# Output stage from products of rounded parts, and token units placed singly between the links of a chunk inverse

## The diff under test

In the output stage the weights and the mixed tokens are split into rounded and low parts, and each float32 product becomes three. Two of the eight weight pieces are loaded during the attention stage into a buffer that attention no longer reads; the others follow through the four parts of that buffer. In the first block the low parts move from GpSimd to VectorE, and the 16 units are mixed, rounded and subtracted one at a time at places between the links of the inverse, where most were mixed in groups of three before. In the very first preparation the decay rates come after the r units and the decays after the g units, instead of after the k units. The diff, cut to its core:

```diff
@@ -741,7 +741,9 @@
                             round_lerp(0, name, i)
                         if name == "k":
                             low_out(0, 6)
+                        if name == "r":
                             rates(m, e)
+                        if name == "g":
                             decays(m, e)
                     keys(m, e)
                     gate(m, e)
...
                     act.wait_ge(s["pE2"], ready)
                     copy_two(iv2, 2, "S2E2")
                     act.wait_ge(s["pE4"], ready)
                     act.wait_ge(s["X1"], ready)
                     copy_two(iv1, 7, "S4E4")
+                    lerps(15, ("g", 0))
                     if m is not None:
                         decays(m, e)
-                    lerps(15, ("g", 1), ("g", 2), ("g", 3))
+                    lerps(15, ("g", 1))
                     act.wait_ge(s["pE8"], ready)
                     copy(iv["E2"], 2, "E8")
                     if m is not None:
                         keys(m, e)
                         if m + 1 < STEPS:
                             round_weights(m + 1, "k")
+                    lerps(14, ("k", 0))
+                    lerps(15, ("g", 2))
                     act.wait_ge(s["pZY"], 2 * n + 1)
                     copy_two(iv1, 4, "ZY")
...
-                    if prep and at == 14:
-                        for name, i in (("k", 0), ("k", 1), ("k", 2), ("k", 3), ("r", 0), ("r", 1)):
-                            low_lerp(prep, name, i)
-                    if prep and at == 15:
-                        for name, i in (("r", 2), ("r", 3), ("g", 0), ("g", 1), ("g", 2), ("g", 3)):
-                            low_lerp(prep, name, i)
-                        for i in range(ND // 2):
-                            low_lerp(prep, "v", i)
...
+                def low_lerp(ps, name, i):
+                    n = unit(ps, name, i)
+                    v.wait_ge(s["hi"], n + 1)
+                    pair_of = slice(2 * i, 2 * i + 2)
+                    tt(lerpL[name][:, pair_of, :], tmp[n % 3][:, :, :], lerpR[name][:, pair_of, :].bitcast(F32), ALU.subtract).then_inc(s["lo"], 1)
...
                     for name in LERPS:
-                        lerped(0, *((name, i) for i in range(ND // 2)))
+                        for i in range(ND // 2):
+                            lerped(0, (name, i))
+                            if i:
+                                low_lerp(0, name, i - 1)
                         low_weights(m, name)
-                        if name == "k":
+                        low_lerp(0, name, ND // 2 - 1)
...
+                    if prep and at == 15:
+                        lerped(prep, ("g", 0))
+                    if m is not None:
                         low_weights(m, "gv")
+                    add_to_x("X2", "pX2", "X1")
                     if prep and at == 15:
-                        lerped(prep, ("g", 1), ("g", 2), ("g", 3))
-                    add_to_x("X2", "pX2", "X1")
+                        lerped(prep, ("g", 1))
                     if m is not None:
                         rates(m, e2)
+                    if prep and at == 15:
+                        low_lerp(prep, "g", 0)
                     add_to_x("X4", "pX4", "X2")
+                    if prep and at == 14:
+                        lerped(prep, ("k", 0))
+                    if prep and at == 15:
+                        lerped(prep, ("g", 2))
                     if before is not None:
                         tail(n - 1, e2)
+                    if prep and at == 15:
+                        low_lerp(prep, "g", 1)
                     add_to_x("X8", "pX8", "X4")
+                    if prep and at == 14:
+                        lerped(prep, ("k", 1))
+                    if prep and at == 15:
+                        lerped(prep, ("g", 3))
                     if prep and at == 9:
                         x_scaled(prep)
                     if m is not None:
                         keys(m, e2)
                         bonus_keys(m, e2)
                     if prep and at == 14:
-                        lerped(prep, ("k", 0), ("k", 1), ("k", 2))
+                        low_lerp(prep, "k", 0)
+                        lerped(prep, ("k", 2))
                     if prep and at == 15:
-                        lerped(prep, ("v", 0), ("v", 1), ("v", 2))
+                        low_lerp(prep, "g", 2)
+                        lerped(prep, ("v", 0))
...
+                    if prep and at == 14:
+                        low_lerp(prep, "k", 1)
+                        lerped(prep, ("k", 3))
+                    if prep and at == 15:
+                        lerped(prep, ("v", 1))
                     v.wait_ge(s["pTT"], ready)
                     for hd in range(2):
                         up = slice(hd * HEAD, hd * HEAD + 32)
                         o = nc.vector.tensor_copy(iv["X"][up, :, 32:CH], four(3)[up, :, 32:CH])
                     o.then_inc(s["TT"], 1)
+                    if prep and at == 14:
+                        low_lerp(prep, "k", 2)
+                        lerped(prep, ("r", 0))
+                    if prep and at == 15:
+                        low_lerp(prep, "v", 0)
+                        lerped(prep, ("v", 2))
                     if m is not None:
                         gate(m, e2)
-                        if m + 1 < STEPS:
-                            low_weights(m + 1, "kr")
                     if prep and at == 14:
-                        lerped(prep, ("k", 3), ("r", 0), ("r", 1))
+                        low_lerp(prep, "k", 3)
                     if prep and at == 15:
+                        low_lerp(prep, "v", 1)
                         lerped(prep, ("v", 3))
+                    if m is not None and m + 1 < STEPS:
+                        low_weights(m + 1, "k")
+                    if prep and at == 14:
+                        lerped(prep, ("r", 1))
+                    if prep and at == 15:
+                        low_lerp(prep, "v", 2)
+                        low_lerp(prep, "v", 3)
+                    if m is not None and m + 1 < STEPS:
+                        low_weights(m + 1, "r")
...
             with nc.Block() as block:
+                @block.sync
+                def _(sp):
+                    for k in range(2):
+                        sp.dma_start(latent[:, 1 + k, :], d["w_out_2"][0][k * P:(k + 1) * P, :]).then_inc(s["wo"], 16)
+                    sp.wait_ge(s["wo"], 16 * 2)
+
...
-        wo = sb("wo", [P, ND, D])
+        woR = sb("woR", [P, ND, D], F32R)
+        wo = [latent[:, (k + 1) % 4, :] for k in range(ND)]
+        woL = sb("woL", [P, ND, D], F32R)
+        mR, mL = sb("mR", [P, 2, ND, P], F32R), sb("mL", [P, 2, ND, P], F32R)
...
+        def three(o, xR, xL, yR, yL, first, last):
+            nc.tensor.matmul(o, xR, yR, start=first, stop=False)
+            nc.tensor.matmul(o, xR, yL, start=False, stop=False)
+            return nc.tensor.matmul(o, xL, yR, start=False, stop=last)
+
+        def low(eng, l, x, rounded):
+            return eng.tensor_tensor(l, x, rounded.bitcast(F32), ALU.subtract)
...
-                for k in range(ND):
-                    sp.dma_start(wo[:, k, :], d["w_out_2"][0].rearrange("(k q) n -> q k n", q=P)[:, k, :]).then_inc(s[f"wo{k}"], 16)
+                for k in range(2, ND):
+                    if k >= 4:
+                        sp.wait_ge(s["woL"], k - 3)
+                    sp.dma_start(wo[k], d["w_out_2"][0][k * P:(k + 1) * P, :]).then_inc(s[f"wo{k}"], 16)
...
+                    pe.wait_ge(s["mL"], b + 1)
+                    for k in range(ND):
+                        if b == 0:
+                            pe.wait_ge(s["woL"], k + 1)
+                        for hf in range(2):
+                            t = slice(hf * HALF, (hf + 1) * HALF)
+                            three(bank[b % 2][:, t], mR[:, b % 2, k, :], mL[:, b % 2, k, :], woR[:, k, t], woL[:, k, t], k == 0, False)
                     for hf in range(2):
-                        t = slice(hf * HALF, (hf + 1) * HALF)
-                        for k in range(ND):
-                            if b == 0 and hf == 0:
-                                pe.wait_ge(s[f"wo{k}"], 16)
-                            nc.tensor.matmul(bank[b % 2][:, t], mixed[:, k, tb], wo[:, k, t], start=(k == 0), stop=False)
                         for k in range(hf * 4, hf * 4 + 4):
                             m = nc.tensor.matmul(bank[b % 2][:, k * P:(k + 1) * P], xT[:, k, tb], ai[:, :], start=False, stop=(k % 4 == 3))
                     m.then_inc(s["p"], 1)
 
...
+                def round_mixed(b):
+                    if b >= 2:
+                        act.wait_ge(s["p"], b - 1)
+                    nc.scalar.activation(mR[:, b % 2, :, :], mixed[:, :, b * P:(b + 1) * P], ACT.Copy).then_inc(s["mR"], 1)
+
+                round_mixed(0)
+                for k in range(ND):
+                    if k >= 2:
```

(65 more changed lines are left out.)

## What the kernel has to compute

```python
# RWKV-7: every projection sees its own mixture of a token and the one before it
xx = token_shift(h) - h
lerp = lambda j: h + xx * mu[j]
xr, xw, xk, xv, xa, xg = (lerp(j) for j in range(N_LERP))
r = xr @ w_in[0]
k = xk @ w_in[1]
v = xv @ w_in[2]
g = xg @ w_in[3]
...
# hybrid layer, its end
mixed = jnp.concatenate([att * jax.nn.silu(gate_a), ssm * jax.nn.silu(gate_s)], axis=-1)
y = jnp.einsum('bse,ed->bsd', mixed, w_out)
return layer_norm(DEEPNORM_ALPHA * x + y, ln_g, ln_b)
```

## Where the time went without the edit

| | us |
|---|---|
| median of 3 runs | 4228.05 (4226.29 to 4229.31) |
| profiled execution, its own time | 4213.98 |
| span of the profile | 4212.3 |
| TensorE busy | 3918.6 (93% of the span) |
| VectorE busy | 2541.5 (60%) |
| ScalarE busy | 1646.6 (39%) |
| GpSimd busy | 299.3 (7%) |
| output stage, from its first instruction to the end | 142.8 |

### Profiler output for the unedited kernel

How to read it: one execution, slowest core, us unless ns; L and a number is a source line. 1 busy time by engine, 2 the same in 40 slices (tenths; PEclk the granted TensorE clock), 3 DMA queues, 4 the chain that set the end, 5 groups by cost and what they waited for, 6 DMA issues and landing times. The chain is left out here.

```text
span 4212.3 us, 137314 instructions
## 1 busy us (share of the span) xinstructions
PE 3918.6 (93%) x60394; PEld 3198.2 (76%) x60394; DVE 2541.5 (60%) x5558; ACT 1646.6 (39%) x3548; POOL 299.3 (7%) x324
## 2 busy tenths in 40 slices
PE   4999999999999998999889799999998999596889
PEld 4888888898888887888768688888886666344754
DVE  5677777777777777767531544444543654876532
ACT  3444444444444444444321333322232233556531
POOL 3000120001200022000000000000000000000000
PEclk8999999999999999999999999999999999697999
DMA  2222222322232222222151333333332110100010
GB/s 73 83 80 82 78 63 82 88 75 80 63 87 82 80 71 69 79 79 79 36 154 46 90 95 96 96 98 100 95 90 65 34 31 16 47 1 1 1 56 35
DMA packets 525759, 290.02 MB, mean 69 GB/s; under 512 B 34544, under 2 KB 514016, under 8 KB 525216
## 3 DMA queue, kind: packets, MB, share of 16 engines
q1 hardware_dynamic: 525216, 281.90, 23.1%
HBM read 267.55 MB, written 12.58 MB: 67 GB/s over the span
## 5 line engine op out<-in xcount | busy, mean ns | idle before, releaser
L1340 PE MATMUL b_bank<-b_hR,b_wR 128*128 128x512 f32 x1024 | 399.2, 390 | 12.9 <-DVE b_wL L1345 12.9
L1340 PE MATMUL b_bank<-b_hL,b_wR 128*128 128x512 f32 x1024 | 398.9, 390 | 0.0
L1340 PE MATMUL b_bank<-b_hR,b_wL 128*128 128x512 f32 x1024 | 398.8, 389 | 0.0
L1345 DVE TENSOR_TENSOR b_wL<-latent,b_wR 128x1024 fp32r<-128x1024 f32 (+1 forms) x144 | 192.6, 1341 | 116.0 <-ACT b_wR L1423 96.4
L1050 DVE TENSOR_TENSOR a_iv_X<-a_bank,a_iv_X 128x256 f32<-128x256 f32 x256 | 108.6, 424 | 210.9 <-PE a_bank L497 210.9
L1340 PEld LDWEIGHTS b_bank<-b_hR,b_wR 128*128 128x128 f32 x1024 | 192.6, 188 | 52.9 <-issue 13.0
L762 ACT ACTIVATE a_iv<-a_bank 128x512 f32<-128x512 f32 x192 | 114.9, 598 | 296.5 <-PE a_bank L503 170.5
L1340 PEld LDWEIGHTS b_bank<-b_hR,b_wL 128*128 128x128 f32 x1024 | 192.5, 188 | 40.2
L1340 PEld LDWEIGHTS b_bank<-b_hL,b_wR 128*128 128x128 f32 x1024 | 192.6, 188 | 39.9
L1137 DVE SCALAR_TENSOR_TENSOR a_S<-a_bank,a_scr,a_pr_H 128x64 f32<-128x64 f32 x256 | 72.6, 284 | 173.9 <-PE a_bank L617 173.9
L1423 ACT ACTIVATE b_wR<-latent 128x1024 fp32r<-128x1024 f32 x128 | 134.2, 1052 | 107.7 <-issue 90.5
(11 more groups left out here) (503 smaller groups left out, 11015.3 us busy)
## 6 DMA issues: line engine op xcount, KB each, us to landing
latent<-in_b_w_in SPq DMA_DIRECT2D x128, 512.0 KB, 4.0
a_wt_k<-in_a_w_in SPq DMA_DIRECT2D x128, 256.0 KB, 2.7
a_wt_r<-in_a_w_in SPq DMA_DIRECT2D x128, 256.0 KB, 3.0
a_wt_g<-in_a_w_in SPq DMA_DIRECT2D x128, 256.0 KB, 2.7
a_wt_v<-in_a_w_in SPq DMA_DIRECT2D x128, 256.0 KB, 2.9
latent<-in_b_w_out SPq DMA_DIRECT2D x16, 1024.0 KB, 5.7
rwkv_out<-a_ybuf SPq DMA_DIRECT2D x64, 128.0 KB, 2.9
latent<-in_a_w_out SPq DMA_DIRECT2D x16, 512.0 KB, 4.1
```

The lines of the kernel that those rows point to most:

```text
L1340: m = nc.tensor.matmul(o, a, b, start=(first and i == 0), stop=(last and i == 2))
L1345: return eng.tensor_tensor(l, x, rounded.bitcast(F32), ALU.subtract)
```

## Expected

TensorE was taken to set the time where the change acts. Output stage 27 us, three transitions about 25 and the very first preparation 7 sum to 59 us off 4228: 4169 us, range 4143 to 4192.

## On the chip

Faster: a run takes 1.1% less time than it did.

The kernel takes 4177.98 us, median of 4 runs (4173.54 to 4183.9), against 4227.39 before; the ratio is 0.9886, 95% interval 0.9874 to 0.9897, so it is 44 to 53 us faster. The forecast was 4169, with a range of 4143 to 4192.

A forecast was written before the change was run, and what follows sets the result against it.

The forecast's parts named there:

- Products of rounded parts: Output stage: three products of rounded parts cost 0.68 us against 0.88 for one float32; 22 us over seven blocks.
- First block of the output stage: Output stage's first block, paced by arriving weights before, by rounding and subtraction afterwards: estimated 5 us less.
- Transitions: Two steps before a pass ends: units spread singly win 1 to 2 and 6 to 8 us; three transitions, about 25.
- The forecast's rival: VectorE's low parts wait for ScalarE inside the inverse, stretching six steps by 8 us each: 4242 us; chance 0.02 slower.
- The very first preparation: Token units before the first step: 53 us long, loses a wait behind the decay rates, about 7 us.

## Afterwards

### Why the prediction was right, and where a term was wrong

**The main cause.** About half of the gain is the output stage, where each float32 product became three products of rounded parts. With the new output stage alone, and the first block as before, the kernel took 4194.89 us, 28 us less than before (0.9935, interval 0.9919 to 0.9952); within the stage seven blocks of 128 tokens went from 15.52 to 12.68 us each. The other half lies in the first block. There a step is timed from its mark, GpSimd's small power at its head. The very first preparation of token units, before the first step, is some 13 us shorter: the first mark came at 121.8 us on average in two traces before, and comes at 108.7 in four with the new preparation. As kernel time that preparation alone brought 9 us (5 to 14). The rest is three later transitions between passes, the pairs of steps (14 and 15 of a pass) in which the next pass's units are prepared, 3 us each. 25 to 28, 9 to 13 and 9 make 43 to 50, and 49 were measured.

**Products of rounded parts: right, one figure too large.** The forecast took 0.88 us for a float32 product of 512 columns and 0.68 for three products of rounded parts (0.227 each), 22 us over seven blocks. It was 19.9: of the block's 2.84 us each of 16 products has 0.18, so with three at 0.68 the float32 product had cost 0.86, not 0.88. The 0.88 came from dividing a row's duration by its eight products, and that duration holds the tail of the last one. The instruction behind the row starts 6.86 us after it, 0.86 for each product (timeline of TensorE before the change):

```profile
4085.50 7.03 PE L2619 MATMUL o_bank<-o_wo,mixed 128*128 128x512 f32 x16
4092.36 1.05 PE L2621 MATMUL o_bank<-o_ai,xT 128*128 128x128 f32 x8
```

The Trainium skill, on the page "FP8 and Floating Point Precision", section "TensorE Precision Notes", says that a true float32 product is four passes through the array. Four passes at 0.227 would be 0.91 by that page, as an estimate; the trace gives 0.86, 3.8 of them.

**First block of the output stage: size right, reason wrong.** The forecast had this block paced by arriving weights before and by rounding and subtraction afterwards, and gave an estimate of 5 us less, as two of the eight weight pieces are there when the stage begins. From attention's last gate to the first eviction it was 24.8 us and is 19.9. But the first product still comes 4.5 us behind that gate, and from there on TensorE had waited only 0.60 us for weights before the change and does not wait at all now. Of the gain 2.8 us are the cheaper products of any block. The other 2 are time at a low clock, with those waits: the first block took 4.62 us more than an ordinary one and takes 2.46 more, as the granted clock is 0.50 over its first 5.25 us. That the estimate met 4.9 was luck.

**Transitions: the step that failed.** The forecast said that 16 units placed singly between the links of the inverse would win 1 to 2 us of step 14 and 6 to 8 of step 15, although VectorE took over the low parts, since part of VectorE's busy time was lost to GpSimd beside it. Three transitions should have given 25 us and gave 8 to 9. Step 14 came as forecast, 1.1 us shorter on average (38.4 to 37.3). Step 15 went from 42.6 to 40.9, 1.6 us. The loss to GpSimd was real, but little larger than the work that came in its place. In the first pass, mark to mark, VectorE was busy for 32.39 and 34.23 us in steps 14 and 15 before, and is for 31.87 and 33.28 after. With the low parts cut to a single column (most of their arithmetic left out) it was busy for 28.41 and 28.58, and step 15 fell from 41 to 37 us. So some 9.6 us of a pair had gone with GpSimd's subtractions and 8.2 come back as VectorE's own: 1.5 are left of the pair's gain of 3. The move from GpSimd accounts for about that, and the spreading for the rest. A transition with hardly any subtraction takes 73.3 us on average, with it on VectorE 78.2, with it on GpSimd and the units spread 79.6, and before the change 81.0. The 7.7 us from 81.0 to 73.3 come near the 8 of the forecast; the new subtractions took 5 of them. The forecast's rival, 8 us more in each of the six steps from waits inside the inverse, did not come: all six got shorter, by 0.3 to 2.8 us.

In step 15 the queue of VectorE is full from the head of the step until the last unit of the v projection, but for 0.97 us, and TensorE waits for those units (the waits of TensorE in step 15 after the change: engine, line, waited for, us in total, times, longest):

```profile
PE a_bank L394 <- DVE a_lerpL_v L925: 5.2, 2, 2.7
PE a_bank L394 <- DVE a_lerpL_g L925: 1.1, 1, 1.1
```

In front of the last two subtractions VectorE splits the next step's k weights for 1.22 us (its timeline). Whether the other order shortens the wait was not tried.

```profile
573.91 1.22 DVE L930 TENSOR_TENSOR a_wL_k<-a_wt_k,a_wR_k 128x1024 fp32r<-128x1024 f32 x1
575.04 1.29 DVE L925 TENSOR_TENSOR a_lerpL_v<-a_tmp,a_lerpR_v 128x512 fp32r<-128x512 f32 x2
```

Behind the waits the granted clock is 0.50 (0.88 over the whole step), and products of 256 columns follow each other in 0.21 us in place of 0.12 (TensorE's timeline), so that part of what is left of the excess over an ordinary 30 us is clock.

```profile
576.59 0.41 PE L394 MATMUL a_bank<-a_lerpR_v,a_wR_v 128*128 128x256 f32 x1
576.81 0.41 PE L395 MATMUL a_bank<-a_lerpL_v,a_wR_v 128*128 128x256 f32 x1
577.02 0.41 PE L396 MATMUL a_bank<-a_lerpR_v,a_wL_v 128*128 128x256 f32 x1
```

**The very first preparation: right reason, a second one left out.** The forecast gave 7 us for a wait behind the decay rates. With that order alone changed the first step's mark came at 115.40 us in one trace, 6 to 7 earlier than the 121.16 and 122.45 of the old one. What the forecast left out is that the low parts moved here too: with both changes the mark came between 107.10 and 111.35. Before, mixing was stretched by GpSimd's subtraction beside it, and that subtraction took 1.3 to 2.3 us where VectorE's takes 0.68. All mixtures of two groups of VectorE and the low parts of one projection, before (operation, count, ns least/median/most):

```profile
L925 DVE SCALAR_TENSOR_TENSOR a_tmp<-a_xtok,a_dcols,a_hT x128: 468/476/1506, 36.7 to 1611.2; 128x256 f32<-128x256 f32 x128
...
L838 POOL TENSOR_TENSOR a_lerpL_v<-a_tmp,a_lerpR_v x16: 1267/1489/2253, 72.7 to 1612.4; 128x512 fp32r<-128x512 f32 x16
```

and after:

```profile
L918 DVE SCALAR_TENSOR_TENSOR a_tmp<-a_xtok,a_dcols,a_hT x128: 471/479/830, 36.2 to 1590.2; 128x256 f32<-128x256 f32 x128
...
L925 DVE TENSOR_TENSOR a_lerpL_v<-a_tmp,a_lerpR_v x16: 681/686/692, 61.9 to 1592.4; 128x512 fp32r<-128x512 f32 x16
```

A mixture of 476 ns took up to 1506 beside GpSimd; the longest without its subtractions is 830. The Trainium skill, on the page "SBUF — State Buffer", section "SBUF: two separate sides", says that a VectorE instruction with two inputs in SBUF and a GpSimd instruction that reads SBUF hold a shared pair of ports by an exclusive lock, so that the later one waits until the other has ended. These rows agree, as no mixture lost more than 1.03 us, less than a subtraction takes; and so does VectorE's addition to the inverse, which has one input in PSUM and took 0.42 us also where it ran beside a subtraction (at 575.90 before the change, within three that lasted from 574.09 to 578.24).

**The total** missed the forecast of 4169 by 9 us. Two misses of opposite sign met, which was luck: 16 us too many for the transitions, and some 6 too few for the first preparation by its mark (2 by the kernel's time). The range held the result in its upper half.

### What to carry to other kernels

Where TensorE is the bound and an operand pair is used often enough to pay for splitting it, three products of rounded parts (512 columns, full clock) cost 0.68 us here where one float32 product cost 0.86. The rounding and subtraction must fit beside them on ScalarE and VectorE, as they do here with 12.68 us per block. Work that moves between GpSimd and VectorE is to be priced by what both do together: add the new instructions to the queue of VectorE, take off what GpSimd had stretched, and look at the one stretch where the queue is full. The same move of 16 units was worth 4 to 8 us in the very first preparation and about 1.4 in a transition, where the links of an inverse share the queue; that this is the reason was not tested.

### What was not expected of the hardware

GpSimd's subtractions had cost VectorE more time than doing them itself. The 64 low parts take up 38 us of its queue and the output stage 19 more, and its busy time rose by 11.5, so some 46 us of stretching went. Traces with the same first preparation differ by some microseconds where nothing was changed: the first step's mark came at 107.10, 107.15, 109.23 and 111.35 us; in the latter two the granted clock between 66 and 78 us was 0.72 and 0.68, where it was 1.00 in the first two.
